# The order of a DRAM scratch: 512-byte runs at the store, or at the load

## The diff under test

The scratch becomes two: one for the first eight tiles, as before, and one for the other 120 tiles in which a group's values for a partition stand in one run of 7,680 bytes. A store becomes two transfers, of 512 bytes and of 7,680 bytes for each partition; so each store adds 32 to its semaphore. The load for the first eight tiles reads 8 KB runs, as before; each of the other 15 loads reads 16 runs of 512 bytes for each partition.

```diff
+PER_STORE = 2 * 16
...
-                    sp.wait_ge(stored[2 + j // 2], 16 * (GROUPS // STAGES))
+                    sp.wait_ge(stored[2 + j // 2], PER_STORE * (GROUPS // STAGES))
...
-                sp.dma_start(near[:, c % 2, :, :, :].rearrange("p g j t -> p (g j t)"),
-                             p.gates[:, c:c + 1, :, :].rearrange("p a g n -> p (a g n)")).then_inc(g_in[c % 2], 16)
+                mine = near[:, c % 2, :, :, :]
+                if c == 0:
+                    sp.dma_start(mine.rearrange("p g j t -> p (g j t)"),
+                                 p.gates_first[:, :, :].rearrange("p g n -> p (g n)")).then_inc(g_in[0], 16)
+                else:
+                    at = slice((c - 1) * READ * GROUP, c * READ * GROUP)
+                    sp.dma_start(mine.rearrange("p g j t -> p g (j t)"), p.gates[:, :, at]).then_inc(g_in[c % 2], 16)
...
-                    act.dma_start(p.gates[:, :, g:g + 1, :].rearrange("p c a n -> p c (a n)"),
-                                  spread_of(g).rearrange("p (c j) t -> p c (j t)", j=READ)).then_inc(stored[stage_of(g)], 16)
+                    act.dma_start(p.gates_first[:, g:g + 1, :].rearrange("p a n -> p (a n)"),
+                                  spread_of(g)[:, 0:READ, :].rearrange("p j t -> p (j t)")).then_inc(stored[stage_of(g)], 16)
+                    act.dma_start(p.gates[:, g:g + 1, :].rearrange("p a n -> p (a n)"),
+                                  spread_of(g)[:, READ:TILES, :].rearrange("p j t -> p (j t)")).then_inc(stored[stage_of(g)], 16)
...
-        gates = nc.dram_tensor("gates", (P, TILES // READ, GROUPS, READ * GROUP), F32, kind="Internal").ap()
+        gates = (nc.dram_tensor("gates_first", (P, GROUPS, READ * GROUP), F32, kind="Internal").ap(),
+                 nc.dram_tensor("gates", (P, GROUPS, (TILES - READ) * GROUP), F32, kind="Internal").ap())
```

More of the change, by code:

```diff
@@ L1932, in _ @@
             for n in range(STAGES):
-                sp.wait_ge(stored[n], 16 * (GROUPS // STAGES))
+                sp.wait_ge(stored[n], PER_STORE * (GROUPS // STAGES))
             load_gates(0)
@@ L2098, in copy_quad @@
                 if q % 4 == 0 and g >= STAGES:
-                    act.wait_ge(stored[stage_of(g)], 16 * (g // STAGES))
+                    act.wait_ge(stored[stage_of(g)], PER_STORE * (g // STAGES))
                 at = 4 * (q % 4)
@@ L2229, in peer @@
         p = Named()
-        p.gates = gates
+        p.gates_first, p.gates = gates
         p.best = sb("peer_best", [P, TT, 2 * HEADS, TOP])
```

## The computation

```python
def peer_ffn(x, wq, keys, u, v):
    ...
    top, pos = lax.top_k(cand, PEER_TOPK)
    eidx = jnp.take_along_axis(cidx, pos, axis=-1)
    gate = jax.nn.softmax(top, axis=-1)
    ...
        act = jax.nn.gelu(jnp.einsum('td,tkd->tk', xb, u[ib]))
        return jnp.einsum('tk,tkd->td', gb * act, v[ib])
```

## Where the time went without the edit

| | |
|---|---|
| median of 3 runs | 3636.61 us |
| profiled execution, span | 3634.1 us |
| PE (matmul) busy | 3180.5 us, 88% |
| DVE busy | 2378.4 us, 65% |
| ACT busy | 791.2 us, 22% |
| DMA | 943.34 MB, mean 260 GB/s |
| scratch stores, issue to landing | 16 of 1 MB at 16.7 us, 16 of 1 MB at 22.5 us (medians) |
| scratch loads, issue to landing | 32 of 1 MB at 18.8 us (median) |

### One profiled run, no edit

One profiled execution on the slowest core, in us unless ns is written; L12 is line 12 of the kernel. 1 busy time (PEld: TensorE's weight loads), 2 busy tenths in 40 slices (PEclk: granted clock), 3 DMA queues, 4 the chain that ended last, 5 costly groups with the idle time before them and its releaser, 6 DMA issues. The chain is left out here.

```text
span 3634.1 us, 40345 instructions
## 1 busy us (share of the span) xinstructions
PE 3180.5 (88%) x13476; PEld 2220.9 (61%) x13476; DVE 2378.4 (65%) x5204; ACT 791.2 (22%) x1998; POOL 886.4 (24%) x864
## 2 busy tenths in 40 slices
PE   7967879698799999999688788787887999999996
PEld 6746668565466666666276566676555666666652
DVE  4666438987776666666647654489777666666665
ACT  2433322166000000000024333212660000000000
POOL 0013113156222222222200231131562222222222
PEclk9979789799899999999999887898998999999998
DMA  3101021589999999999731011215999999999996
GB/s 115 52 1 51 24 82 53 178 302 387 356 417 417 416 417 416 416 416 402 276 105 35 1 51 36 81 55 189 326 373 355 417 417 416 417 416 415 416 401 268
DMA packets 235344, 943.34 MB, mean 260 GB/s; under 512 B 19584, under 2 KB 85632, under 8 KB 164864
## 3 DMA queue, kind: packets, MB, share of 16 engines
q0 software_dynamic: 73728, 536.90, 36.3%
q1 hardware_dynamic: 95360, 370.31, 27.0%
q10 hardware_dynamic: 66048, 33.56, 3.1%
HBM read 904.52 MB, written 35.65 MB: 259 GB/s over the span
## 5 line engine op out<-in xcount | busy, mean ns | idle before, releaser
L2009 PE MATMUL bank<-peer_x_late,xT 128*128 128x256 f32 x4096 | 939.7, 384 | 91.8 <-ACT peer_acts_u L2085 49.0
L2009 PEld LDWEIGHTS bank<-peer_x_late,xT 128*128 128x128 f32 x4096 | 787.0, 193 | 304.1 <-issue 148.7
L2147 DVE CUSTOM_DVE_ANT_0 peer_slots<-peer_slots,wide 128x1024 f32<-128x1024 f32 x512 | 628.5, 1228 | 512.1 <-DMA peer_slots<-in_peer_uv,peer_rows 509.7
L1951 POOL DMA_INDIRECT peer_slots<-in_peer_uv,peer_rows x512 | 523.3, 1022 | 1457.3 <-DVE h L2164 1320.0
L2029 PE MATMUL bank<-ring,peer_acts_u 128*128 128x512 f32 x1280 | 587.8, 604 | 61.6 <-DVE peer_acts_u L2184 61.3
L2164 DVE SCALAR_TENSOR_TENSOR h<-peer_slots,peer_coef,h 128x1024 f32<-128x1024 f32 x404 | 518.1, 1282 | 7.2
L2029 PEld LDWEIGHTS bank<-ring,peer_acts_u 128*128 128x128 f32 x1280 | 245.8, 193 | 321.9 <-issue 309.4
L2029 PE MATMUL bank<-ring,wide 128*128 128x512 f32 x768 | 344.5, 593 | 2.7 <-DMA ring<-in_peer_uv 2.5
L2029 PEld LDWEIGHTS bank<-ring,wide 128*128 128x128 f32 x768 | 145.2, 190 | 154.7 <-issue 141.8
L2139 DVE TENSOR_TENSOR peer_hot<-iota,peer_picks 128x512 f32<-128x512 f32 x256 | 167.8, 701 | 54.5 <-PE bank L1998 43.4
L2085 ACT ACTIVATE peer_acts_u<-bank 128x256 f32<-128x256 f32 x160 | 60.4, 381 | 655.8 <-PE bank L2009 655.7
(11 more groups left out here) (465 smaller groups left out, 4013.3 us busy)
## 6 DMA issues: line engine op xcount, KB each, us to landing
xT<-in_peer_ut SPq DMA_DIRECT2D x256, 512.0 KB, 16.8
ring<-in_peer_uv SPq DMA_DIRECT2D x256, 512.0 KB, 16.3
peer_staging<-gates SPq DMA_DIRECT2D x32, 1024.0 KB, 18.8
ring<-in_w_in SPq DMA_DIRECT2D x48, 512.0 KB, 3.7
ring<-in_peer_wq SPq DMA_DIRECT2D x32, 512.0 KB, 3.6
gates<-ring ACTq DMA_DIRECT2D x16, 1024.0 KB, 16.7
gates<-peer_staging ACTq DMA_DIRECT2D x16, 1024.0 KB, 22.5
nsa_w<-in_cmp_w SPq DMA_DIRECT2D x2, 4096.0 KB, 12.2
```

The costliest lines, as they stand in the source:

```text
L1951: nc.gpsimd.indirect_dma_start(out=p.slots[:, n % ROW_SLOTS, :], out_offset=None, in_=A["peer_uv"], in_offset=bass.IndirectOffsetOnAxis(ap ...
L2009: last = nc.tensor.matmul(k.bank[bank_of[j]][:, 0:DENSE], u_raw[:, j % U_RING, b * P:(b + 1) * P], p.x_late[:, b, :], start=b == 0, stop=b ...
L2147: nc.vector.tensor_tensor_reduce(out=u, in0=u, in1=k.wide[:, t, :], scale=1.0, scalar=0.0, op0=ALU.mult, op1=ALU.add, accum_out=p.dots[:, ...
```

## Measured

Change in run time: +0.73%.

The changed kernel takes 3663.89 us (median of 4 runs, 3658.4 to 3666.91) beside 3636.65 us before on the same chip: ratio 1.0073, 95% interval 1.0061 to 1.0084. It is 27 us slower; the profiled execution spans 3665.2 us against 3634.1.

The account below looks back on a forecast made before the run. The prediction took full DMA engines to bound the store stretch and PE, with DMA close behind, the dense one. A gain of 50 us less a loss of about 30 made 20 us less: 3615 us, range 3575 to 3670.

Parts of the forecast that it names:

- DMA work is merely moved from the store stretch to the dense stage: Both layers: 15/16 of short packets go from store to load, taking about 13 us of DMA time per layer along.
- most of PE's idle time ahead of the dense stage goes: End of each store stretch: unfilled store queue frees ScalarE; most of 20.86 us idle plus some holding goes, 25 us per layer.
- a short read costs 0.9 us more per load and stops PE 1 to 2 us: Dense stage: 15 short-packet loads per layer each stop PE, losing 13 to 18 us per layer, about 30 in all.
- the loss comes through loads of u that stand behind the gates: Dense stage: gate loads in 2048 short packets queue ahead of u and v, for which PE waited only 7.4 us.
- The stated way to the other side: Dense stage: gate loads hold the queue some 3 us longer; 30 stalls cost 90 us against 50 gained; slower had 0.32.
- PE sets the pace with DMA close behind: Dense stretch: PE is busy 254.84 of 260 us and sets the pace, though DMA is full at 417 GB/s.

## Review

### Why the prediction was wrong

The main cause of the 27 us: reading the gates back in 512-byte runs takes more DMA time than the kernel has to spare in its dense stage, and this costs more than the store in long runs gives. With the new store but 8 KB reads the kernel took 3613.89 us, with the short reads 3663.89 us: the short reads cost 50 us, and the store gains 23. In the two dense stages the DMA engines, full in both kernels, took 49 us more for the same bytes, and the stages were 42 us longer.

- *That DMA work is merely moved from the store stretch to the dense stage, 13 us per layer.* Right in direction, but more came back than left. The time of the stores' queue fell by 28 us of all 16 engines in the run (3.1% of 3634.1 us to 2.3% of 3665.2), and that of the loads' queue rose by 38 (27.0% to 27.8%).
- *That most of PE's idle time ahead of the dense stage goes, with some of the holding of ScalarE: 25 us per layer.* This step failed; 23 us came in the whole run. The hold did go (0.45 us at the last store, 11.85 before), but PE's idle time only fell from 20.86 to 11.41 us. The first load of the gates waits for the last store to land, and from the start of that store's issue to the load it still took 23.0 us, where it had taken 25.1 with the hold in it: most of the held time was needed for the data anyway, on full engines (share 1.02 and 412 GB/s at 900 to 940 us). The two store stretches gained 13 us in the changed kernel, less than the 28 us of DMA time that they were spared.
- *That a short read costs 0.9 us more per load and stops PE 1 to 2 us, 30 us in all.* This term failed too; it was too small. 15 loads at 1 to 2 us are 15 to 30 us per layer and 30 to 60 in all, not the 13 to 18 and 30 that were summed, so the sum used the low end of its own price. On a queue of its own a load took 3.70 us of DMA time in short packets and 2.56 in long ones: 1.14 us, 34 us over 30 loads. The price of the whole was 50 us, 1.67 a load, inside the 1 to 2 us.
- *That the loss comes through loads of u that stand behind the gates.* It does in the changed kernel (PE waits 34.8 us for u and v at 1040 to 1780 us, 9.2 before), but while PE stood 10.06 us for one such load the DMA engines were full (share 1.02), so it is mostly where the shortage shows. With the loads of the gates on another queue PE waited for neither u nor v, VectorE waited 72.8 us for the gates instead, and the kernel took 3671.24 us. A part that is due to the order of the loads is not excluded: behind one hold of 19 us the engines themselves ran short, by about 5 us.
- *The stated way to the other side: short packets lose their share against the gathers, 3675 us.* The time was near by luck: its 90 us of loss against 50 of gain were 50 against 23. The reason was not the main one. With 11 of 16 groups read, still in short packets, the kernel took 3623.78 us; a cost per packet would have left 34 us of the 50. With no short packets, but other reads behind which the DMA time rose by 110 us, it took 103 us longer.

The sum thus had a gain of 50 us where 23 were measured and a loss of 30 where 50 were: both errors made the forecast too fast. "PE sets the pace with DMA close behind" was the reading that hid it: PE was busy 98% of 1040 to 1300 us, but the DMA share there was 1.02, so DMA time added to it came back as idle time of PE.

Of the 50 us, 34 are the short packets' own time by the price from the separate queue. On the queue where they really stood they took more: by the trace's packet records a 512-byte packet took 30.4 ns there on average, 117 us for the 61,440 of them, where the same bytes in 8 KB packets took 76. That is 41 of the 50 us. The gathers' queue took 8 us more (36.8% of 3613.5 us to 36.5% of 3665.2). How these add up to PE's lost time is argued and not shown; PE also runs slower after a stop (16 matmuls in 5.12 us instead of 3.62 after 10.06 us idle, at a granted clock of 0.53).

The Trainium skill, "DMA: Bandwidth & Descriptors", section "Specifications", gives 512 bytes as the least transfer for the full line rate. The measurement decides otherwise here: 48.1 us x 16 engines over 26853 packets is 29 ns for 512 bytes, and 33.3 x 16 over the same bytes is 20 ns, in long packets.

### What to carry to other kernels

Here both sides of the scratch ran on full DMA engines (share 1.05 at the end of the store stretch, 1.02 in the dense stage), and neither had time to spare for short packets; that a side with spare time would take them for nothing is likely and was not tried. Price a layout by the DMA time of its packets in the stage where they move (queue share times the window), and expect about the whole of it on the span where the share is at 1. A wait that moves to another buffer when a load changes its queue, with the time unchanged, suggests throughput rather than order; look whether the DMA engines stay full during the wait. Ending a hold at an issue gains little where the next step waits for the same data to land anyway.

### What the runs showed of the hardware

- Latency and DMA time of short packets come apart. On a queue of its own a 1 MB load of 512-byte runs landed after 56.5 us where 8 KB runs took 10.8, for 1.14 us more DMA time. Its 128 packets per engine then come 441 ns apart on average. In that stretch the gathers' queue took 58.6% of 740 us for 24162 packets and that of u and v 35.4% for 28452, 287 and 147 ns a packet; with the short one's 29 that makes 463 ns, an estimate of one packet from each queue in turn. The Trainium skill, "DMA: Bandwidth & Descriptors", section "Queues, rings and completion order", also has the engines go round the queues by packets, but typically of 9 to 17 descriptors each; this load moved about as slowly as one 512-byte run a turn.
- SP's issue of the next load was held up to 21.68 us behind one load of 2048 short packets, and stood at 0.33 us behind loads in 4 KB and 8 KB runs.
- 0.46 MB of long packets beside each load cost 3.4 us each (103 us over 30), with the engines full at 331 GB/s; the gathers' unchanged packets took 40 us more in that run. That the reads cost more than their bytes was not explained.
